# Modulation sums of 23 chunks kept in the arena and added over the partitions together at the stage boundaries

### What does this kernel compute?

```python
def first_block(x, c, ...):
    c_act = jax.nn.silu(c)
    for i in range(DEPTH):
        mod = c_act @ mod_w[i] + mod_b[i]
        sh1, sc1, g1, sh2, sc2, g2, sh3, sc3, g3 = jnp.split(mod, 3 * N_SUB, axis=-1)
        h = modulate(rmsnorm(x, norm_g[i, 0]), sh1, sc1)
        x = x + FFN_RES * g1[:, None, :] * swiglu(h, ffn_w13[i, 0], ffn_w2[i, 0])
        h = modulate(rmsnorm(x, norm_g[i, 1]), sh2, sc2)
        ...
        x = x + g2[:, None, :] * m
        h = modulate(rmsnorm(x, norm_g[i, 2]), sh3, sc3)
        x = x + FFN_RES * g3[:, None, :] * swiglu(h, ffn_w13[i, 1], ffn_w2[i, 1])
    return rmsnorm(x, final_norm_g)
```

### What was edited?

In 23 of the bodies the chunk's sum stays in a place of its own in the arena (the places that the first and the third pair of weight buffers held at the start), and `mod_turn` and `mod_add` are left out there. The kept sums are turned together, with four matmuls for each chunk as before and one addition of the bias for all: five chunks after the first feed-forward, seven after the second, six after the third, and the last five after a product of the second layer's mixer. Three norms wait for the added columns before they use the same bank. A body with a kept sum is written out instead of running in the loop, as its place is a constant.

```diff
+        def mod_place(n):
+
+            return ar(2128 + n * MODC if n < 8 else 10320 + (n - 8) * MODC, MODC)
+
+        def mod_products(dve, c, ks, first=False, kept=None):
 
             for k in ks:
                 half, t = k // 4, k % 4
                 w = mraw[mod_pair(c)][half][:, t, :]
                 if t == 0:
                     dve.wait_ge(mod_landed[mod_pair(c)][half], mod_landings(c))
-                total = modp_first[c] if first else modp
+                total = modp_first[c] if first else kept[0] if kept else modp
                 if k == 0:
-                    if not first:
+                    if kept:
+                        dve.wait_ge(mod_cols, kept[1])
+                    elif not first:
                         dve.wait_ge(mod_cols, c)
...
+        kept_at = {}
+
+        def mods_turn(lo, hi, at):
+
+            @block.tensor
+            def _(pe):
+                pe.wait_ge(mod_added, lo)
+                pe.wait_ge(mod_step, 8 * hi)
+                for c in range(lo, hi):
+                    for j in range(4):
+                        i = at + 4 * (c - lo) + j
+                        last = TE.matmul(ps[7][:, i:i + 1], mod_place(kept_at[c])[:, j * P:(j + 1) * P], cs("ones", 0, 1),
+                                         start=True, stop=True)
+                last.then_inc(mod_cols, hi - lo)
+
+        def mods_add(lo, hi, at):
+
+            @block.vector
+            def _(dve):
+                dve.wait_ge(mod_cols, hi)
+                bias = COL["mod_b"][0]
+                VE.tensor_tensor(modc[:, 4 * lo:4 * hi], ps[7][:, at:at + 4 * (hi - lo)],
+                                 cols[:, bias + 4 * lo:bias + 4 * hi], ALU.add).then_inc(mod_added, hi - lo)
...
-        def ffn(call, n_mod, mod0, residual, next_mod=None):
+        def ffn(call, n_mod, mod0, residual, next_mod=None, keep={}, turned_mods=None):
...
                         if q == 0:
-                            if mod is not None:
+                            if mod is not None and not kept:
                                 mod_turn(pe, mod)
...
-                    if t == 0 and mod is not None:
+                    if t == 0 and mod is not None and not kept:
                         mod_turn(pe, mod)
...
                     if mod is not None:
-                        mod_products(dve, mod, range(4 * t, 4 * t + 2))
+                        mod_products(dve, mod, range(4 * t, 4 * t + 2), kept=kept)
...
-                if mod is not None:
+                if mod is not None and not kept:
                     mod_add(dve, mod)
...
                 loop = hi - lo > 1
+                place = keep.get(lo)
+                if place is not None:
+                    assert not loop
+                    kept_at[mod0 + lo] = place
+                freed = keep.get("freed", 0)
+
+                def kept(i):
+                    if place is None:
+                        return None
+                    return mod_place(place), freed
...
+                cuts = [1] + [i for i in keep if i != "freed" and 1 < i < min(n_mod, FG - 1)]
                 if n_mod == FG:
-                    emit(1, FG - 1, with_mod)
+                    for lo, hi in zip(cuts, cuts[1:] + [FG - 1]):
+                        emit(lo, hi, with_mod)
                     if residual is not None:
                         gate_row(residual)
                     emit(FG - 1, FG, with_mod)
                 else:
-                    emit(1, n_mod - 1, with_mod)
+                    cuts = [i for i in cuts if i < n_mod - 1]
+                    for lo, hi in zip(cuts, cuts[1:] + [n_mod - 1]):
+                        emit(lo, hi, with_mod)
                     emit(n_mod - 1, n_mod, with_mod)
...
                 mod_first(next_mod, place_free=True)
+            if turned_mods is not None:
+                mods_turn(*turned_mods, 0)
 
             add_residual(residual)
+            if turned_mods is not None:
+                mods_add(*turned_mods, 0)
...
-        ffn(0, FG, PRE, (mod_at(0, 2), 0.5))
+        ffn(0, FG, PRE, (mod_at(0, 2), 0.5), keep={6: 0, 7: 1, 8: 2, 9: 3, 10: 4}, turned_mods=(PRE + 6, PRE + FG))
...
-        ffn(1, FG, PRE + FG + 1, (mod_at(0, 8), 0.5), next_mod=PRE + 2 * FG + 1)
-
-        norm_x(lambda k, n: col("norm_g", 24 + k, n), (mod_at(1, 0), mod_at(1, 1)))
-        ffn(2, N_MOD - PRE - 2 * FG - 1, PRE + 2 * FG + 1, (mod_at(1, 2), 0.5))
+        ffn(1, FG, PRE + FG + 1, (mod_at(0, 8), 0.5), next_mod=PRE + 2 * FG + 1,
+            keep={2: 0, 3: 1, 4: 2, 5: 3, 6: 4, 7: 5, 8: 6, 9: 7, 10: 13, "freed": PRE + FG}, turned_mods=(18, 25))
+
+        norm_x(lambda k, n: col("norm_g", 24 + k, n), (mod_at(1, 0), mod_at(1, 1)), mods_before=25)
+        ffn(2, N_MOD - PRE - 2 * FG - 1, PRE + 2 * FG + 1, (mod_at(1, 2), 0.5),
+            keep={0: 0, 1: 1, 2: 2, 3: 3, 4: 8, 5: 9, 6: 10, 7: 11, 8: 12, "freed": 25}, turned_mods=(25, 31))
...
-        norm_x(lambda k, n: col("norm_g", 32 + k, n), (mod_at(1, 3), mod_at(1, 4)))
+        norm_x(lambda k, n: col("norm_g", 32 + k, n), (mod_at(1, 3), mod_at(1, 4)), mods_before=31)
...
+        mods_turn(31, N_MOD, L)
+        mods_add(31, N_MOD, L)
         keep_rows(keep_qa)
 
+        @block.tensor
+        def _(pe):
+            pe.wait_ge(mod_added, N_MOD)
         narrow_turn(32, ps[7])
```

More of the change, by code:

```diff
@@ L302, in mod_landings @@
             return c * 16 - 16 * (PRE - 2)
-        def mod_products(dve, c, ks, first=False):
+        def mod_place(n):
+            return ar(2128 + n * MODC if n < 8 else 10320 + (n - 8) * MODC, MODC)
+        def mod_products(dve, c, ks, first=False, kept=None):
             for k in ks:
@@ L854, in slot, with pe_body @@
                 return (h0 + j) % RING
-            def pe_body(pe, i, first, last_body, mod):
+            def pe_body(pe, i, first, last_body, mod, kept):
                 for t in range(2):
@@ L944, in act_body, with dve_body @@
                     hi_next(act, i, 5, static)
-            def dve_body(dve, i, static, mod):
+            def dve_body(dve, i, static, mod, kept):
                 for t in range(2):
                     if mod is not None:
-                        mod_products(dve, mod, range(4 * t, 4 * t + 2))
+                        mod_products(dve, mod, range(4 * t, 4 * t + 2), kept=kept)
                     lo_next(dve, i, 2 * t, static)
@@ L952, in dve_body @@
                     if mod is not None and not gate_first:
-                        mod_products(dve, mod, range(4 * t + 2, 4 * t + 4))
+                        mod_products(dve, mod, range(4 * t + 2, 4 * t + 4), kept=kept)
                     dve.wait_ge(silu_done, hb + t + 1 + 2 * i)
@@ L981, in _ @@
                         with pe.Fori(lo, hi) as i:
-                            pe_body(pe, i, False, False, mod_of(i))
+                            pe_body(pe, i, False, False, mod_of(i), kept(i))
                     else:
-                        pe_body(pe, lo, lo == 0, lo == FG - 1, mod_of(lo))
+                        pe_body(pe, lo, lo == 0, lo == FG - 1, mod_of(lo), kept(lo))
                 @block.scalar
@@ L998, in _ @@
                         with dve.Fori(lo, hi) as i:
-                            dve_body(dve, i, False, mod_of(i))
+                            dve_body(dve, i, False, mod_of(i), kept(i))
                     else:
-                        dve_body(dve, lo, True, mod_of(lo))
+                        dve_body(dve, lo, True, mod_of(lo), kept(lo))
             def with_mod(i):
```

### What did one profiled run look like?

The page is one execution under the profiler, slowest core; times in us unless marked ns, Lnnn a source line. Parts: engine busy times, 40 slices in busy tenths (PEclk is TensorE's granted clock), DMA queues, the critical chain, the costliest instruction groups (busy, mean ns, idle before and its releaser), DMA issues.

```text
span 1902.3 us, 32318 instructions
## 1 busy us (share of the span) xinstructions
PE 1741.1 (92%) x11770; PEld 1585.9 (83%) x11770; DVE 1257.4 (66%) x2117; ACT 882.1 (46%) x1412; POOL 69.5 (4%) x118
## 2 busy tenths in 40 slices
PE   4999989798999899996888999898999899889998
PEld 4899988677999889985677999798977698779997
DVE  5777768557778778765455555579985565455554
ACT  1444457534444434444574444444355554544443
POOL 1000001100000000000001000100000000000000
PEclk9999999989999999999899999899899899999999
DMA  9798846656888588863314666344522155326662
GB/s 344 265 301 297 289 133 179 132 165 237 302 288 288 175 322 292 293 178 109 112 45 116 217 191 185 120 155 145 148 80 73 56 175 169 121 71 203 188 181 75
DMA packets 116486, 352.73 MB, mean 185 GB/s; under 512 B 9850, under 2 KB 44682, under 8 KB 107056
## 3 DMA queue, kind: packets, MB, share of 16 engines
q1 hardware_dynamic: 100960, 262.18, 44.3%
q10 hardware_dynamic: 12432, 78.65, 12.1%
q0 software_dynamic: 3008, 10.74, 1.7%
HBM read 347.31 MB, written 4.22 MB: 185 GB/s over the span
## 4 chain that ended last, share of the span: by engine, by line
PE 74%; DVE 12%; ACT 6%; issue 4%; DMA 4%; POOL 0%; ACTq 0%; DVEq 0%; POOLq 0%
PE ps L678 63%; DVE w_lo L187 3%; PE ps L563 2%; ACT w_hi L181 2%; DVE arena L2101 1%; DVE arena L318 1%; PE ps L2407 1%; PE ps L2487 1%; PE ps L327 1%; DMA arena<-in_small 1%; DVE resid L1059 1%; DMA arena<-in_mod_w 1%; PE ps L1799 1%; PE ps L1738 1%; DMA raw<-in_stream 1%
## 5 line engine op out<-in xcount | busy, mean ns | idle before, releaser
L678 PE MATMUL ps<-t_hi,w_hi 128*128 128x256 f32 x2552 | 734.5, 288 | 14.1 <-DVE arena L2101 5.3
L678 PE MATMUL ps<-t_lo,w_hi 128*128 128x256 f32 x2552 | 726.5, 285 | 0.0
L678 PE MATMUL ps<-t_hi,w_lo 128*128 128x256 f32 x2552 | 726.3, 285 | 0.0
L678 PEld LDWEIGHTS ps<-t_hi,w_hi 128*128 128x128 f32 x2552 | 491.8, 193 | 31.4 <-issue 15.8
L678 PEld LDWEIGHTS ps<-t_lo,w_hi 128*128 128x128 f32 x2552 | 492.2, 193 | 2.2
L678 PEld LDWEIGHTS ps<-t_hi,w_lo 128*128 128x128 f32 x2552 | 492.1, 193 | 0.2
L187 DVE TENSOR_TENSOR w_lo<-raw,w_hi 128x1024 fp32r<-128x1024 f32 x240 | 289.8, 1222 | 198.6 <-ACT w_hi L181 198.6
L929 DVE TENSOR_TENSOR w_lo<-raw,w_hi 128x1024 fp32r<-128x1024 f32 x258 | 313.7, 1224 | 159.6 <-ACT w_hi L918 159.6
L918 ACT ACTIVATE w_hi<-raw 128x1024 fp32r<-128x1024 f32 x258 | 269.2, 1053 | 177.5 <-PE ps L678 177.5
L181 ACT ACTIVATE w_hi<-raw 128x1024 fp32r<-128x1024 f32 x240 | 248.4, 1054 | 156.2 <-PE ps L678 144.5
L678 PE MATMUL ps<-w_hi,g_hi 128*128 128x512 f32 x440 | 177.2, 403 | 4.6 <-DVE g_lo L958 4.5
(11 more groups left out here) (313 smaller groups left out, 1660.5 us busy)
## 6 DMA issues: line engine op xcount, KB each, us to landing
raw<-in_stream SPq DMA_DIRECT2D x498, 512.0 KB, 4.4
arena<-in_mod_w ACTq DMA_DIRECT2D x72, 1024.0 KB, 7.2
grow<-gate_scratch POOLq DMA_DIRECT2D x6, 512.0 KB, 9.3
u_scratch<-u_keep ACTq DMA_DIRECT2D x1, 3072.0 KB, 34.0
arena<-u_scratch POOLq DMA_DIRECT2D x8, 256.0 KB, 3.1
small<-in_small POOLq DMA_DIRECT2D x1, 1368.0 KB, 25.6
resid<-in_x POOLq DMA_DIRECT2D x1, 1024.0 KB, 17.1
arena<-in_mem POOLq DMA_DIRECT2D x1, 1024.0 KB, 5.2
```

What stands on the lines that cost most here:

```text
L678: last = TE.matmul(out, lhs, rhs, start=start and i == 0, stop=stop and i == 2)
```

### How fast was the old version?

| | before |
|---|---|
| median of 3 runs | 1907.64 us (1905.02 to 1911.17) |
| the profiled execution's time | 1904.13 us |
| its span | 1902.3 us |
| TensorE (PE) busy | 1741.1 us (92%) |
| VectorE (DVE) busy | 1257.4 us (66%) |
| ScalarE (ACT) busy | 882.1 us (46%) |
| DMA, over the span | 185 GB/s |
| share of TensorE in the chain that ended last | 74% |
| share of L327 in that chain | 1% |

### What was predicted before the run?

The prediction took TensorE to bound the feed-forward bodies: 1907.6 us less 14.8 us for 19 turns, plus about 4 us given back at boundaries with added waits, makes 1897 us, range 1891 to 1905 us.

### Did it help?

Slower: a run takes 1.0% more time than it did.

| | before | after |
|---|---|---|
| median | 1906.33 us (1904.58 to 1911.17, 4 runs) | 1926.80 us (1924.37 to 1928.60, 4 runs) |
| span of the profiled execution | 1902.3 us | 1923.4 us |
| PE busy | 1741.1 us (92%) | 1754.2 us (91%) |
| DVE busy | 1257.4 us (66%) | 1256.9 us (65%) |
| share of PE and DVE in the chain that ended last | 74%, 12% | 63%, 19% |

The ratio is 1.0105, with a 95% interval of 1.0086 to 1.0125: the change made the kernel about 20 us slower. The forecast was 1897 us, so a faster kernel.

A forecast was written before the change was run, and what follows sets the result against it.

The forecast's parts named there:

- A body shorter by one turn is still TensorE's: Feed-forward bodies: TensorE still sets the time with a turn removed; 19 turns at 0.78 us take off 14.8 us.
- Writing the bodies out should cost nothing: Feed-forward bodies written out instead of looped: no added time, as written-out bodies ending the third feed-forward showed no gap.
- The turns after the first and second feed-forward: Kept sums turned at these two boundaries: some 4 and 5.5 us, hidden while VectorE adds the residual.
- The losses after the third feed-forward and in the second mixer: Kept sums turned there: six chunks lose about 1.5 us, five chunks delay VectorE's splits by about 2 us.
- The transfer limit: Weight blocks and chunks land late at stage starts, bodies keep 18 us, total 1912 us; any slower result had chance 0.06.

### Why was the prediction wrong?

The main cause of the loss: the sums turned together at the stage boundaries stand in front of the norm. With the 20 to 28 matmuls at each boundary cut to one, the kernel took 1909.8 us (1.0020 of the kernel before), and with them 1926.8 us (1.0105). The bodies from which they were taken gained nothing in exchange.

**"A body shorter by one turn is still TensorE's": this is the step that failed.** The prediction took 14.8 us off the time for 19 turns, on the ground that VectorE was busy for only 14.14 of 18.00 us. Measured, a body whose turn was taken out lasted 18.16 us instead of 18.02 us. The busy share could not tell it: VectorE's work there lies in a round of waits, from the used weight block over its split, the products of the modulation and two multiplications of the gate to the gate's low part, which TensorE's next product reads, and that low part was ready only 0.06 us before TensorE began the product behind the turn. After the change TensorE waited 0.90 us for it. In the kernel before that round already set the body, by about 0.1 us: with VectorE's last two products of each chunk cut to one column a body with its turn took 17.93 us. With VectorE's second gate moved ahead of two products the body was 17.15 us and the kernel, otherwise as changed, took 1898.2 us. So 0.9 us a body was there to be had, and the 14.8 us were a fair size for a step whose condition did not hold.

The Trainium skill, in "Perfetto Trace Analysis", section "Identifying the Most-Contended Engine", says to optimize the engine with the highest occupancy first, and to judge TensorE's headroom by its share of peak arithmetic and by the busy share of its weight loads. By occupancy TensorE was the one to relieve: before the change its matmuls were busy for 92% of the span, its weight loads for 83% and VectorE for 66%. The measurement differs: relieved of eight instructions in a body, it waited instead. The Trainium skill, in "Perfetto Trace Analysis", section "Optimization Strategy", says to look for what blocks an engine in its gaps and for the signal it waits on; the trace agrees, with the addition that in the kernel before the turn filled the gap, and the signal had to be looked for where there was no gap.

**"Writing the bodies out should cost nothing": wrong, and small.** The kernel before with only its bodies written out had bodies of 18.13 to 18.16 us instead of 18.02 us, about 2.5 us over 19 bodies; its time was 1909.0 us against 1907.6 us, which is not clear of zero. The prediction had looked at bodies without products of the modulation, where no such wait ends last.

**The turns after the first and second feed-forward, which at 4 and 5.5 us "should hide" under the residual: the overlap failed.** They took 5.4 and 8.9 us. They began only when the last down product had been issued, at 257.5 and 646.8 us, and the residual ended 3.5 us behind that. The delay was 1.9 and 5.5 us instead of none. Part of the size is the clock: one turn takes 0.79 us at a granted clock of 1.00, so seven would take 5.5 us and still outlast the residual by 2 us, but the granted clock fell from 1.00 (2.4 GHz) to 0.50 (1.2 GHz) at about 650 us, in the midst of them, and they took 8.9 us.

**The losses after the third feed-forward and in the second mixer, forecast as 1.5 and 2 us: right in kind, the first half of its size.** They measured 3.1 and 2.4 us.

**The transfer limit, the way named to the other side,** did not bind: bodies of 17.15 us ran with the same transfers. Its bodies did keep their 18 us, but by VectorE's round, and the time ended on that side, at 1926.8 us and not at 1912 us, by the boundaries.

The sum as it was: 12.9 us of delays at four boundaries where 4 had been forecast, some 2.5 us from writing the bodies out, and nothing gained in the bodies. The other 5 or so of 20.5 us are open: about 1 us of slower norm work behind the third feed-forward goes with the turns, the rest was not followed.

### What carries over to other kernels?

A chain of waits that runs through one engine without a gap does not show that this engine alone sets the time: another limit can end at the same moment. Before a piece of work is taken off the full engine, look up what the next instruction behind it waits for and when that was ready: here it was ready 0.06 us before, so the turn's 0.8 us were worth nothing until the gate on another engine was moved ahead of two products.

Work that is moved to a stage boundary is free only if it ends before the next stage's first need and if nothing is queued behind it. Here the boundary had 3.5 us to spare after the first and second feed-forward, the moved work took 5.4 and 8.9 us, and the norm's matmuls stood behind it, on TensorE behind the turns themselves and on VectorE behind the single addition that waited for them.

### What did the runs show of the hardware?

TensorE's granted clock fell while it issued matmuls of one column one after the other. In the changed kernel, behind the second feed-forward, the stretch from 646.80 to 655.80 us has TensorE busy for 8.90 of 9.00 us at a mean granted clock of 0.68. Until 650 us the clock is 1.00 (2.4 GHz) and some 11 of these instructions fall into each microsecond, from 651 to 655 us it is 0.50 (1.2 GHz) and they are 6 or 7, and the busy row is full in both. So a filled busy row does not go with the full clock. The Trainium skill, in "TensorE: Matmul & The Clock Gate", section "What's actually happening", says that the throttled state is the default and that recent activity lifts it. The busy row of this trace does not show that activity, since the level fell at about 650 us with TensorE busy throughout; what of the activity counts, no run here shows.

The turns alone do not make the lower clock there. In the first 14 us behind the residual the mean granted clock was 0.64 with them, 0.76 with them cut to one matmul, 0.77 with the bodies of the kernel before written out and all turns in their places, and 0.88 in the kernel before.

The same body took some 0.1 us longer written out (18.13 to 18.16 us) than in a hardware loop (17.99 to 18.04 us), with the same instructions on all engines. In both the low part of the gate ended the wait. The cause is open.
